# The last combination of a mixture-of-experts step moved between engines

**Trace summary.** How to read it: one execution, slowest core, us unless ns; L and a number is a source line. 1 busy time by engine, 2 the same in 40 slices (tenths; PEclk the granted TensorE clock), 3 DMA queues, 4 the chain that set the end, 5 groups by cost and what they waited for, 6 DMA issues and landing times. The chain is left out here.

```text
span 1718.0 us, 23422 instructions
## 1 busy us (share of the span) xinstructions
PE 1447.2 (84%) x8501; PEld 1099.9 (64%) x8502; DVE 893.3 (52%) x1518; ACT 599.0 (35%) x1030; POOL 202.2 (12%) x167
## 2 busy tenths in 40 slices
PE   4699999947599899589998499988997886999960
PEld 1588888847466545366665499987994454666640
DVE  1411212175458363545665747537984755645548
ACT  2311212143345202134554641116773122544433
POOL 1100000021000013220110200000000251101126
PEclk9899999979799899789999699997997997999985
DMA  7466654640100450348996522210005316978863
GB/s 289 182 223 229 235 198 173 180 93 1 33 1 1 167 178 25 159 167 299 387 395 234 199 74 75 74 44 10 1 2 175 121 42 252 344 286 307 325 211 130
DMA packets 81565, 280.10 MB, mean 163 GB/s; under 512 B 12456, under 2 KB 35728, under 8 KB 59440
## 3 DMA queue, kind: packets, MB, share of 16 engines
q1 hardware_dynamic: 70496, 239.15, 38.8%
q0 software_dynamic: 10096, 36.33, 6.0%
q10 hardware_dynamic: 864, 3.15, 0.4%
HBM read 249.00 MB, written 34.85 MB: 165 GB/s over the span
## 5 line engine op out<-in xcount | busy, mean ns | idle before, releaser
L548 PEld LDWEIGHTS psum<-exact 128*128 128x128 f32 x1920 | 236.2, 191 | 46.9 <-issue 46.9
L548 PE MATMUL psum<-exact 128*128 128x258 f32 x1920 | 246.0, 287 | 13.1 <-PEq L393 13.1
L2001 PE MATMUL psum<-exact,exact 128*128 128x512 f32 x912 | 230.6, 408 | 1.9 <-DVE exact L2145 1.9
L2001 PEld LDWEIGHTS psum<-exact,exact 128*128 128x128 f32 x912 | 171.2, 188 | 54.9 <-issue 17.2
L2296 PE MATMUL psum<-exact,exact 128*128 128x256 f32 x1440 | 176.1, 285 | 5.5 <-DVE exact L2403 5.5
L2296 PEld LDWEIGHTS psum<-exact,exact 128*128 128x128 f32 x1440 | 175.1, 194 | 5.9 <-DVE exact L2403 5.9
L836 PE MATMUL psum<-higher 128*128 128x512 f32 x400 | 174.0, 595 | 2.7 <-PEq L763 1.4
L2010 PE MATMUL psum<-lower,higher 128*128 128x512 f32 x304 | 141.1, 607 | 0.9 <-issue 0.3
L836 PEld LDWEIGHTS psum<-higher 128*128 128x128 f32 x400 | 75.8, 191 | 95.5 <-issue 93.9
L2154 DVE TENSOR_TENSOR exact<-higher,exact 128x2048 fp32r<-128x2048 f32 x40 | 91.7, 2292 | 55.2 <-ACT exact L2101 55.2
L618 DVE COPY lower<-psum 128x258 f32<-128x258 f32 x40 | 17.1, 426 | 155.9 <-PE psum L548 155.9
(11 more groups left out here) (331 smaller groups left out, 2178.5 us busy)
## 6 DMA issues: line engine op xcount, KB each, us to landing
lower<-in_moe_w SPq DMA_DIRECT2D x56, 1024.0 KB, 8.4
higher<-in_ada_w SPq DMA_DIRECT2D x48, 1024.0 KB, 4.9
higher<-in_moe_w SPq DMA_DIRECT2D x40, 1024.0 KB, 7.8
y_rows<-higher SPq DMA_DIRECT2D x32, 512.0 KB, 5.7
higher<-in_ev_w_in SPq DMA_DIRECT2D x15, 1032.0 KB, 6.9
higher<-in_od_w_in SPq DMA_DIRECT2D x12, 1024.0 KB, 4.9
lower<-mod_rows SPq DMA_DIRECT2D x14, 512.0 KB, 8.5
higher<-in_ev_w_out SPq DMA_DIRECT2D x4, 1536.0 KB, 12.8
```

What stands on the lines that cost most here:

```text
L548: last = T.matmul(bank(g % W_BANKS)[:, 0:cw], a, b[:, k], start=(k == 0 and m == 0), stop=(k == KD - 1 and m == 2))
L2001: last = T.matmul(bank(2), a[:, k, :], w, start=(k == 0 and m == 0), stop=(k == KD - 1 and m == 2))
```

**Starting point.**

| what | value |
|---|---|
| time, median of three executions | 1723.41 us (1720.35 to 1723.74) |
| span of the profiled execution | 1718.0 us |
| last matmul of the experts, result copied out | 1661.53 us, 0.69 us long |
| ten gathers, issued by GpSimd | 1666.17 to 1678.38 us |
| DVE, multiply-add of tile 0, 1, 2, 3, 4 (L2504) starts at | 1673.77, 1679.06, 1684.48, 1694.34, 1700.33 us |
| ScalarE reading its accumulator (L1401, L1415) | 196 and 204 ns each |
| DVE, two operations on 128x512 out of PSUM (L2145) | 1.29 us |
| ScalarE loading a function table (L709) | 1.28 us, once in this stage |

**Reference program.**

```python
def _layer_norm(x, g, b):
    mu = jnp.mean(x, -1, keepdims=True)
    var = jnp.mean(jnp.square(x - mu), -1, keepdims=True)
    return (x - mu) * lax.rsqrt(var + LN_EPS) * g + b

# in _block, after the mixer; the experts' output is weighted by two gates per token
x = _layer_norm(DEEPNORM_ALPHA * x + g2 * _hier_moe(x * (1.0 + sc2) + sh2, *moe), ln[2], ln[3])
```

**Modification.** The two gathered rows are weighted and added on TensorE, as products with diagonal matrices of the gates (VectorE makes these from the identity). VectorE reads the sum out of PSUM, multiplies it by `g2` and adds the residual. ScalarE makes the statistics by two passes with an accumulated sum (sum, then sum of squares of x - mean) and the root. VectorE applies the norm in two passes. GpSimd only issues the gathers.

```diff
+            diag = at(BIG + 14 * D, NT, 2, P)
+            junk = at(BIG + 16 * D, D)
+            sums, roots = small[:, 0:3 * NT].rearrange("p (t n) -> p t n", n=3), small[:, 16:16 + 2 * NT].rearrange("p (t n) -> p t n", n=2)
+            def rows_of(t):
+                return bank(2 * (t % 3), 2)
...
                     for t in range(NT):
-                        if t < NT - 1:
-                            sp.wait_ge(whole, t + 1)
-                        else:
-                            sp.wait_ge(whole_last, 1)
+                        sp.wait_ge(whole, t + 1)
...
-                    pool.wait_ge(ln2_in, 32)
-                    for t in range(NT - 1):
-                        norm.late(pool, nc.gpsimd, pchain, t).then_inc(whole, 1)
                     pool.drain()
+                @block.tensor
+                def _(pe):
+                    for t in range(NT):
+                        pe.wait_ge(weighed, 2 * t + 2)
+                        pe.wait_ge(y_in[t], 32)
+                        if t >= 3:
+                            pe.wait_ge(gated, t - 2)
+                        for j in range(2):
+                            for k in range(2):
+                                last = T.matmul(rows_of(t)[:, j * BANK:(j + 1) * BANK], diag[:, t, k, :], yg[:, t, k, j * BANK:(j + 1) * BANK],
+                                                start=(k == 0), stop=(k == 1))
+                        last.then_inc(combined, 1)
                 @block.scalar
                 def _(act):
                     for t in range(NT):
-                        act.wait_ge(y_in[t], 32)
-                        A.mul(yg[:, t, 0, :], yg[:, t, 0, :], gates[:, 0, t:t + 1]).then_inc(best, 1)
+                        act.wait_ge(added, t + 1)
                         if t:
-                            norm.root_of(act, t - 1)
-                            norm.normalise(act, t - 1)
-                    norm.root_of(act, NT - 1)
-                    norm.normalise(act, NT - 1)
+                            act.wait_ge(squared, t)
+                        A.activation(junk, x[:, t, :], ACT.Identity, accum_out=sums[:, t, 0:1]).then_inc(summed, 1)
+                        act.wait_ge(summed, t + 1)
+                        A.mul(sums[:, t, 1:2], sums[:, t, 0:1], -1.0 / D).then_inc(negated, 1)
+                        act.wait_ge(negated, t + 1)
+                        A.activation(junk, x[:, t, :], ACT.Square, bias=sums[:, t, 1:2], accum_out=sums[:, t, 2:3]).then_inc(squared, 1)
+                        act.wait_ge(squared, t + 1)
+                        A.activation(roots[:, t, 0:1], sums[:, t, 2:3], ACT.Sqrt, bias=eps_ln, scale=1.0 / D).then_inc(rooted, 1)
                 @block.vector
                 def _(dve):
+                    def finish(t):
+                        dve.wait_ge(negated, t + 1)
+                        dve.wait_ge(squared, t + 1)
+                        dchain.step(V.scalar_tensor_tensor(x[:, t, :], x[:, t, :], sums[:, t, 1:2], gb[:, 0, :], ALU.add, ALU.mult))
+                        dve.wait_ge(rooted, t + 1)
+                        dchain.step(V.reciprocal(roots[:, t, 1:2], roots[:, t, 0:1]))
+                        dchain.join(dve)
+                        V.scalar_tensor_tensor(x[:, t, :], x[:, t, :], roots[:, t, 1:2], gb[:, 1, :], ALU.mult, ALU.add).then_inc(whole, 1)
+                    for t in range(NT):
+                        for k in range(2):
+                            V.tensor_scalar(diag[:, t, k, :], ident, gates[:, k, t:t + 1], None, ALU.mult).then_inc(weighed, 1)
                     dve.wait_ge(g2_in[i], 32)
+                    dve.wait_ge(ln2_in, 32)
                     for t in range(NT):
-                        a, b = yg[:, t, 0, :], yg[:, t, 1, :]
-                        dve.wait_ge(best, t + 1)
-                        dchain.step(V.scalar_tensor_tensor(a, b, gates[:, 1, t:t + 1], a, ALU.mult, ALU.add))
+                        dve.wait_ge(combined, t + 1)
+                        V.tensor_tensor(yg[:, t, 0, :], rows_of(t), g2[:, min(t, 1), :], ALU.mult).then_inc(gated, 1)
+                        dve.wait_ge(gated, t + 1)
+                        V.scalar_tensor_tensor(x[:, t, :], x[:, t, :], ALPHA, yg[:, t, 0, :], ALU.mult, ALU.add).then_inc(added, 1)
                         if t:
-                            norm.scales(dve, t - 1)
-                        dchain.join(dve)
-                        dchain.step(V.tensor_tensor(a, a, g2[:, min(t, 1), :], ALU.mult))
-                        dchain.join(dve)
-                        dchain.step(V.scalar_tensor_tensor(x[:, t, :], x[:, t, :], ALPHA, a, ALU.mult, ALU.add))
-                        norm.statistics(dve, t)
-                    norm.scales(dve, NT - 1)
-                    dve.wait_ge(ln2_in, 32)
-                    norm.late(dve, V, dchain, NT - 1).then_inc(whole_last, 1)
+                            finish(t - 1)
+                    finish(NT - 1)
```

More of the change, by code:

```diff
@@ L2460, in combine_last @@
             yg = at(HIGH13_AT[2][0], NT, 2, D)
+            diag = at(BIG + 14 * D, NT, 2, P)
+            junk = at(BIG + 16 * D, D)
+            sums, roots = small[:, 0:3 * NT].rearrange("p (t n) -> p t n", n=3), small[:, 16:16 + 2 * NT].rearrange("p (t n) -> p t n", n=2)
             y_in = [sem(f"l{i}_yin{t}") for t in range(NT)]
-            best, whole, whole_last = (sem(f"l{i}_{n}") for n in ("best", "whole", "wholelast"))
-            norm = Norm(f"l{i}_ln2", gb)
+            weighed, combined, gated, added, summed, negated, squared, rooted, whole = (
+                sem(f"l{i}_{n}") for n in ("weighed", "combined", "gated", "added", "summed", "negated", "squared", "rooted", "whole"))
+            def rows_of(t):
+                return bank(2 * (t % 3), 2)
             with nc.Block(no_gpsimd_drain=True) as block:
```

**Forecast.** VectorE was taken to bound the last stage: start, rounds of 5.25 us a tile and tail end near 1704.7 instead of 1714.91, 10 us less, or 12; taking 11, 1723.4 - 11 = 1712.4 us, range 1708.0 to 1716.5.

**Effect.** Faster: a run takes 0.53% less time than it did.

| | before | after |
|---|---|---|
| median, eight executions each | 1721.8 us (1715.96 to 1986.94) | 1710.62 us (1707.95 to 1715.13) |
| span of the profiled execution | 1718.0 us | 1709.0 us |
| first gather issued by GpSimd | 1666.17 us | 1667.49 us |
| first operation that waited for the first pair of rows | 1672.51 us | 1674.25 us |
| end of the last VectorE pass | 1714.91 us | 1705.70 us |

The kernel takes 0.9947 of its time before (95% interval 0.9931 to 0.9962). Of 1721.8 us that is 9.1 us less, with an interval of 6.5 to 11.9 us. The one slow execution before, 1986.94 us, is not in the ratio; the other seven took 1715.96 to 1723.74 us.

What follows compares the result with a forecast made beforehand.

Steps and rivals of the forecast that it cites:

- The collision: Last stage: VectorE passes of 3.24 us, 1.22 alone, collide with GpSimd's 3.33 us norm passes; the change removes that.
- The start: First tile of the last stage: four TensorE matmuls at granted 0.50 take about 3.7 us; data at 1672.5, combined at 1676.3.
- the sum: Last stage's steps added up from data at 1672.5: end near 1704.7 instead of 1714.91, 10 us less.
- 12 if TensorE runs faster: Last stage: 12 us less instead of 10 with a faster TensorE; 11 was taken.
- The rounds and the tail: Last stage: VectorE 5.25 us a tile, ScalarE about 4 hidden; last tile idles VectorE about 1 us, norm 2.7 us.
- VectorE's share before: Last stage before the change: VectorE sets the pace, busy 38.41 of the 44.00 us window.
- The rival: Last stage: ScalarE reloads tables twice a tile (1.28 us each), takes 9 us a tile, about 1726 us; slower 0.02.
- The size: Whole kernel: 11 us less, 1723.4 to 1712.4 us; faster 0.94.

**Why the prediction was right, and which step of it missed.**

The forecast was 1712.4 us with a range of 1708.0 to 1716.5, by a shorter last stage paced by VectorE; measured were 1710.62 us. Direction, size and pacing engine hold; that the end of the stage came out within 0.75 us is in part luck, as errors of both signs cancelled. The main cause as the runs show it: in the kernel before, VectorE and GpSimd did their passes by turns, so the stage took 42.40 us, as long as when VectorE did all of them (42.02 us). The change takes the statistics to ScalarE and the weighting to TensorE, which leaves VectorE 4.98 us of work a tile instead of the 7.83 us that it has when it does all of it, and the stage took 31.45 us.

- **The collision.** The prediction said that VectorE's passes of 3.24 us, against 1.22 us alone, were a collision with GpSimd's norm passes. They were. With these passes left out of the kernel before, all VectorE passes took 1.2 to 1.3 us, and the stage 32.98 us instead of 42.40. With eight useless passes added on GpSimd to the changed kernel, eight VectorE passes grew to 2.12 to 3.38 us, and the kernel took 1724.76 us instead of 1710.62. The trace shows how it works: in the kernel before, GpSimd's pass of 1688.45 us ended at 1691.78, and the VectorE pass that began at 1689.61 ended 1.07 us later, at 1692.85. All seven long passes of that stage (1.80 to 3.24 us) end 1.07 to 1.09 us after a GpSimd pass, as in the rows below: each waited for the end of the other and then did its own work. The Trainium skill, "SBUF — State Buffer", section "SBUF: two separate sides", says that VectorE and GpSimd share a port pair under an exclusive lock, held for a whole instruction. The trace agrees, with this 1.07 us.

```profile
1701.13 3.21 POOL L720 TENSOR_TENSOR lower<-lower 128x1024 f32<-128x1024 f32 x1
...
1702.37 3.05 DVE L2508 TENSOR_TENSOR lower<-lower 128x1024 f32<-128x1024 f32 x1
...
1704.30 3.32 POOL L718 TENSOR_TENSOR lower<-lower 128x1024 f32<-128x1024 f32 x1
1705.46 3.24 DVE L2510 SCALAR_TENSOR_TENSOR lower<-lower 128x1024 f32<-128x1024 f32 x1
```

- **What the collision's end is worth.** The prediction counted the collision as lost time beside the work. It was the price of GpSimd's share: with the same passes given to VectorE the stage took 42.02 us and the kernel 0.9988 of its time before (0.9971 to 1.0006), which is no difference. So moving this work from GpSimd to VectorE alone gives nothing here. What gives the gain is the 2.85 us a tile between 7.83 and 4.98. With the statistics alone back on VectorE a tile takes 6.50 us, 1.52 more than in the changed kernel, and the kernel 1717.36 us as a whole; with the weighting alone back it takes 6.31 us, 1.33 more. These two make up the 2.85 us, so the norm in two fused passes, which takes a pass from ScalarE, spares VectorE nothing. Five tiles at 2.85 us less, and a start 3.92 us later (5.22 us after the data against 1.30), give an estimate of 10.3 us; from 42.02 to 31.45 us are 10.57. The weighting is worth only 1.75 us of the stage, because the later start comes with it.

- **The start: the step that missed.** The prediction priced the first tile's four matmuls by a row of eight that took 3.67 us at the full clock, and so put four at the granted 0.50 at about 3.7 us. The row counts records, and an f32 matmul of this kernel leaves two: the 20 matmuls of the new stage are 40 records. Eight records were four matmuls, so 3.7 us is their price at the higher level, and four at the lower level take twice 3.67 us. Measured: 3.74 us at a granted clock of 1.00 (the 2.4 GHz level, with TensorE kept awake by added matmuls), 5.22 us at 0.73 in the changed kernel, and 6.87 and 6.88 us at 0.55, close to the 1.2 GHz level, with GpSimd made busy and with the statistics back on VectorE. TensorE had stood idle for 11.46 us before in the changed kernel. Keeping it awake gives back 1.1 to 1.5 us of the stage. The forecast's step from the sum's 10 us to 11, halfway to "12 if TensorE runs faster", rests on the same misreading: the higher level was already in the sum.

- **The rounds and the tail.** Predicted were 5.25 us a tile and 1 us of idle time at the last tile; measured were 4.98 and 0.20 us. VectorE has next to no gaps: the records of a tile add up to 5.17 us in 4.98, as some begin before the record ahead of them has ended. ScalarE's statistics with the root took 2.98 us for the last tile (1700.26 to 1703.24), not 4, and VectorE's first norm pass waited only for the 2.67 us to the second accumulator read. Against the sum, the first tile was combined 1.4 us later, and the rest took 2.2 us less. The end was predicted 32.2 us after the data and came 31.45 us after it.

- **VectorE's share before.** The window in which it was read as busy 38.41 of 44.00 us, 1674 to 1718, is not the stage: it begins 1.49 us late and ends 3.09 us after the last VectorE pass. In the stage itself it was busy 38.63 of 42.40 us, so the reading that VectorE sets the pace holds.

- **The rival.** Reloads of ScalarE's function table would have made it the slowest engine. There was one load of 1.28 us in the stage. The Trainium skill, "ScalarE: Activation LUTs", section "Table sets: the hidden batching unit", says that tables come in named sets and that cheap functions such as identity are in every set. The trace agrees: Identity, Square and Sqrt alternate for five tiles behind that one load. The rival's 1726 us was too low: by the prediction's own terms, five rounds of 9 us from 1679 and a last norm of 2.7 us end at 1726.7 on the axis of the trace, some 12 us after the old end, which is a time of about 1735 us.

- **The size.** The forecast of 11 us less stands against 9.1 us by the ratio (6.5 to 11.9) and 11.2 us by the medians. The stage itself gave 10.95 us. In the profiled executions its gathers began 1.32 us later, for reasons that lie ahead of the stage (the experts' last result was copied out at 1662.83 us, not at 1661.53) and that were not looked into.

**What to carry to other kernels.**

Before counting GpSimd as a helper for elementwise work on SBUF, look at the lengths of VectorE's passes beside it: where they stretch until GpSimd's pass has ended, the two engines work by turns, and the helper can be worth nothing, as here. The gain then comes from work that leaves both, to ScalarE and TensorE. When a count in a row is to price a new operation, first count how many records one call leaves, and price the first work on a TensorE that has stood idle between its prices at the lower and the higher clock.

**What the runs showed of the hardware beyond the forecast.**

- A VectorE pass with one operand in PSUM was not held up: 1.21 us in the midst of GpSimd's passes, while passes with both operands in SBUF took 2.12 to 3.38 us. The statistics pass with one input (1.29 us for two halves) kept its length beside GpSimd in the kernel before (from 1692.89 us, beside GpSimd's pass of 1691.85 to 1695.05).
- The same four matmuls after about the same idle time (11.3 to 11.8 us) took 5.22 us in one program and 6.9 us in two others; the granted clock of the stretch, 0.73 and 0.55, goes with it. Why the clock rose sooner in one of them was not tested.
